# Joining the projection stages of a hybrid encoder layer per token tile, and an exponential over two PSUM banks

### What is the reference?

```python
def hybrid_layer(x, ...):                       # x (8, 2048, 1024) f32
    h = rms_norm(x, ln_mix_g)
    proj = h @ w_in                             # 1024 -> 1968 columns
    c_q, c_kv, k_pe, z, xbc, dt_raw = split(proj)   # 256, 128, 32, 512, 1024, 16
    # attention: 8 heads, q/k of 96 (64 + 32 rotary), v of 64
    q = rms_norm(c_q) @ w_uq;  kv = rms_norm(c_kv) @ w_ukv
    q, k = per-head rms_norm, rotary on the last 32
    attn = rms_norm(softmax(q k^T / sqrt(96)) v)
    # SSM: depthwise conv of 5 taps + silu on xbc, two chunked scans, gate silu(z)
    xs, B, C = split(silu(conv(xbc)))           # 512, 256, 256
    y = scan_fwd + scan_bwd + d_skip * xs       # chunks of 128 tokens
    ssm = grouped_rms_norm(y * silu(z))
    x = x + concat(attn, ssm) @ w_out
    return x + square(relu(rms_norm(x) @ w_up)) @ w_down    # 1024 -> 4096 -> 1024
```

### What was edited?

- Stage 1 now handles each token tile whole: x is loaded as float32, normalised on VectorE, transposed by TensorE, and all 1968 columns of w_in are projected. A step of the loop holds also one tile of z, two units (512 tokens x 128 channels) of xbc and two of the convolution. The whole of w_in is loaded before.
- The gated z and the convolved xbc go to DRAM (`zsc`, `xsc`) and are read back during attention, xs and B by transposing DMA.
- The inverse square roots of stage 1 are computed on VectorE from an integer estimate and two Newton steps, instead of ScalarE's square root and a reciprocal.
- Attention works on pairs of key tiles: `ps_l` is 2 buffers of two banks instead of 4 of one, `PT` 4 buffers of 1024 columns instead of 6 of 512.
- The set-up of the scans is done by steps inside attention; the output and the first MLP weights are loaded at the start of the scans.
- SBUF is laid out by explicit offsets.

```diff
-                            T.matmul(ps_l[step % NPL][:], lhsT=KT[0:96, h, tk(kt)], rhs=QT[0:96, h, qsl(qc)], start=True, stop=True).then_inc(p_L, 1)
-                        i = step - 3
+                        for b in range(2):
+                            ins = T.matmul(ps_l[step % NPL][:, b * 512:(b + 1) * 512], lhsT=KT[0:96, h, tk(2 * kp + b)], rhs=QT[0:96, h, qsl(qc)],
+                                           start=True, stop=True)
+                        ins.then_inc(p_L, 1)
+                    i = step - 2
...
+                        A.activation(PT[i % NPT][:], ps_l[i % NPL][:], AF.Exp, scale=96 ** -0.5).then_inc(a_E, 1)
```

The order of TensorE in the new stage 1, cut; step s handles x tile s, projections of tile s - 1, and the older z, X and C units:

```diff
+                for s in range(LAST + 1):
+                        for c in range(3):
+                            ins = T.transpose(psCT[:, tk(c)], cn[t % 2][:, tk(c)], ident_b[:])
...
+                        for dc in range(8):
+                            ins = T.transpose(psT[:, tk(dc)], xn[s % 2][:, tk(dc)], ident_b[:])
...
+                        x_unit(n)
...
+                        T.wait_ge(v_cT, t + 1)
+                            T.wait_ge(v_qn, t)
+                            T.wait_ge(v_Kn, t)
...
+                            ins = T.matmul(psL[:], lhsT=hT2[:, dc, ht(s)], rhs=wA[:, dc, :], start=dc == 0, stop=dc == 7)
...
+                        c_unit(n)
+                            ins = T.matmul(bank("Z", t)[:], lhsT=hT2[:, dc, ht(t)], rhs=wz[:, dc, :], start=dc == 0, stop=dc == 7)
+                        c_unit(n)
+                        x_unit(n)
```

VectorE in the same step, cut:

```diff
+                        V.tensor_copy(cT[t % 2][:].rearrange("p c k -> p (c k)"), psCT).then_inc(v_cT, 1)
+                        raw_evac(n)
+                        V.tensor_reduce(vb[s % 2][:, 3:11], scrq[:].rearrange("p (h d) -> p h d", d=96), AX.X, ALU.add).then_inc(v_redq, 1)
+                        V.tensor_reduce(ssk[t % 2][:], scrk[:].rearrange("p (h d) -> p h d", d=64), AX.X, ALU.add).then_inc(v_redk, 1)
...
+                        ins = V.tensor_scalar(hb[:], v_, EPS, 0.5, ALU.add, ALU.mult)
+                        v_then(V.tensor_scalar(tb[:].bitcast(I32), hb[:].bitcast(I32), 1, None, ALU.logical_shift_right))
+                        v_then(V.tensor_scalar(r_.bitcast(I32), tb[:].bitcast(I32), -1.0, RS_MAGIC, ALU.mult, ALU.add))
+                        for it in range(2):
+                            v_then(V.tensor_tensor(tb[:], r_, r_, ALU.mult))
+                            v_then(V.tensor_tensor(tb[:], tb[:], hb[:], ALU.mult))
+                            ins = V.scalar_tensor_tensor(r_, tb[:], 1.5, r_, ALU.subtract, ALU.mult)
...
+                        V.tensor_scalar(cn[s % 2][:, 0:256], psL[:, 0:256], rb[s % 2][:, 1:2], None, ALU.mult)
+                        V.tensor_scalar(xn[t % 2][:], xin[t % 2][:], rb[s % 2][:, 0:1], None, ALU.mult).then_inc(v_xn, 1)
+                        V.tensor_tensor(qr[t % 2][:], q3[:, :, 64:96], bc(rqk[:, 3:11], 32, 2, [128, 8, 32]), ALU.mult)
+                        V.tensor_tensor(Qtm[t % 2][:, :, 0:64], q3[:, :, 0:64], bc(rqk[:, 3:11], 64, 2, [128, 8, 64]), ALU.mult).then_inc(v_qn, 1)
+                        V.tensor_tensor(Ktm[t % 2][:, :, 0:64], psK[:].rearrange("p (h d) -> p h d", d=64), bc(rqk[:, 11:19], 64, 2, [128, 8, 64]),
+                                        ALU.mult).then_inc(v_Kn, 1)
+                        raw_evac(n)
+                        V.tensor_scalar(KT[0:64, :, tk(t)], KT[0:64, :, tk(t)], gqk[0:64, :], None, ALU.mult).then_inc(v_KT, 1)
```

More of the change, by code:

```diff
@@ L47, in build_nc, with at, region, take @@
         sem = lambda name: es.enter_context(nc.semaphore(name))
-        sb = lambda name, shape, dt=F32: es.enter_context(nc.sbuf_tensor("s_" + name, shape, dt))
+        KB = 1024
+        BASE = nc.sbuf_base + (-nc.sbuf_base) % 64
+        LIMIT = 204 * KB + 3 * KB + 512
+        def at(name, off, shape, dt=F32):
+            size = int(np.prod(shape[1:])) * (2 if dt == BF16 else 4)
+            assert off % 64 == 0 and off + size <= LIMIT, (name, off, size)
+            return nc.alloc_sbuf_tensor_at("s_" + name, shape, dt, offset=BASE + off)
+        def region(start, end):
+            place = [start]
+            def take(name, shape, dt=F32):
+                off = place[0]
+                size = int(np.prod(shape[1:])) * (2 if dt == BF16 else 4)
+                place[0] = off + size + (-size) % 64
+                assert place[0] <= end, (name, place[0] / KB, end / KB)
+                return at(name, off, shape, dt)
+            return take
         s_a, s_v, s_g = sem("a_own"), sem("v_own"), sem("g_own")
@@ L70, in bc @@
             return ap.unsqueeze(axis).to_broadcast(shape)
[L72 to L81, removed]
+        sbc = region(0, 6 * KB)
@@ new lines, in build_nc @@
+        pcol = sbc("pcol", [128, NCOL])
+        pbc = sbc("pbc", [128, NBC])
+        posi = sbc("posi", [128, NT], I32)
+        ident_f = sbc("ident_f", [128, 128])
+        ident_b = sbc("ident_b", [128, 128], BF16)
+        ones_b = sbc("ones_b", [128, 128], BF16)
+        ones_f = sbc("ones_f", [128, 128])
+        epsb = sbc("epsb", [128, 1])
+        dtx = sbc("dtx", [128, NT, 16])
+        QT = at("QT", 6 * KB, [128, 8, S], BF16)
+        KT = at("KT", 38 * KB, [128, 8, S], BF16)
+        Vt = at("Vt", 70 * KB, [128, NT, 8, 65], BF16)
@@ new lines, in build_nc @@
+        negu = sbk("negu", [128, 2, NT, 8])
+        eacs = sbk("eacs", [128, 2, NT, 8])
+        wsb = sbk("wsb", [128, 2, NT, 8])
+        cdec = sbk("cdec", [128, 2, NT, 8])
+        da_hi = sbk("da_hi", [128, 2, NT, 8], BF16)
+        da_lo = sbk("da_lo", [128, 2, NT, 8], BF16)
+        Tb16 = sbk("Tb16", [128, 2, 128], BF16)
+        Tm = sbk("Tm", [128, 2, 128])
+        nmask = sbk("nmask", [128, 2, 128], BF16)
+        dskipI = sbk("dskipI", [128, 8, 128], BF16)
+        gssm = sbk("gssm", [128, 4, 128])
@@ new lines, in build_nc, with yo_state, dve_state, pe4 @@
+        d_wo, v_mixS = sem("d_wo"), sem("v_mixS")
+        d_wup, d_wdn = [sem("d_wup0"), sem("d_wup1")], [sem("d_wdn0"), sem("d_wdn1")]
+        v_hT6, v_x1 = sem("v_hT6"), sem("v_x1")
+        with ExitStack() as ph5:
+            ps5 = lambda name, shape, dt=F32: ph5.enter_context(nc.psum_tensor("p_" + name, shape, dt))
+            sbw = region(O_B, 193 * KB)
+            ypart = hT[:].bitcast(F32).rearrange("p a (b c) -> p (a b) c", c=512)
+            state = [sbw(f"state{d_}", [128, 512]) for d_ in range(2)]
+            prevbf = [sbw(f"prevbf{d_}", [128, 512], BF16) for d_ in range(2)]
+            Et = [sbw(f"Et{i}", [128, 8, 128], BF16) for i in range(2)]
+            Mt = [sbw(f"Mt{i}", [128, 8, 128], BF16) for i in range(2)]
+            xsw = [sbw(f"xsw{i}", [128, 512], BF16) for i in range(2)]
+            t1s = [sbw(f"t1_{i}", [128, 512]) for i in range(2)]
+            yg = sbw("yg", [128, 512])
+            ynb = sbw("ynb", [128, 512], BF16)
+            scr5 = sbw("scr5", [128, 512], BF16)
+            ss5 = sbw("ss5", [128, NT, 4])
+            ps_zz = [ps5(f"ps_zz{i}", [128, 512]) for i in range(4)]
+            ps_cbtr = ps5("ps_cbtr", [128, 512])
+            ps_tr5 = ps_cbtr[:].bitcast(BF16)
+            ps_y = ps5("ps_y", [128, 512])
+            ps_st = ps5("ps_st", [128, 512])
+            ps_yo = ps5("ps_yo", [128, 512])
+            h8 = lambda ap: ap.rearrange("p (h d) -> p h d", d=64)
+            p_zz, a_Et, p_cb, v_Mt, p_y, a_yp = sem("p_zz"), sem("a_Et"), sem("p_cb"), sem("v_Mt"), sem("p_y"), sem("a_yp")
+            g_xsw, p_st, v_st, p_yo, v_t1 = sem("g_xsw"), sem("p_st"), sem("v_st"), sem("p_yo"), sem("v_t1")
+            g_prev, g_yadd, a_prev, v_yg, g_yg = sem("g_prev"), sem("g_yadd"), sem("a_prev"), sem("v_yg"), sem("g_yg")
+            a_s5, v_s5, a_yn, p_tr5 = sem("a_s5"), sem("v_s5"), sem("a_yn"), sem("p_tr5")
+            NU = 2 * NT
+            def yo_state(i, c, d_):
+                n = d_ * NT + i
+                T.wait_ge(g_xsw, n + 1)
+                if n > 0:
+                    T.wait_ge(v_st, n)
+                for g in range(2):
+                    ins = T.matmul(ps_st[:, g * 256:(g + 1) * 256], lhsT=B_tm[:, c, tk(g)], rhs=xsw[c % 2][:, g * 256:(g + 1) * 256], start=True, stop=True)
+                ins.then_inc(p_st, 1)
+                if i > 0:
+                    m = d_ * (NT - 1) + i - 1
+                    if d_ == 0:
+                        T.wait_ge(g_prev, i)
+                    else:
+                        T.wait_ge(a_prev, i)
+                    if m > 0:
+                        T.wait_ge(v_t1, m)
+                    for g in range(2):
+                        ins = T.matmul(ps_yo[:, g * 256:(g + 1) * 256], lhsT=BCt[:, 2 + g, tk(c)], rhs=prevbf[d_][:, g * 256:(g + 1) * 256], start=True, stop=True)
+                    ins.then_inc(p_yo, 1)
+            def dve_state(i, c, d_):
+                n, m = d_ * NT + i, d_ * (NT - 1) + i - 1
+                if i == 0:
+                    V.wait_ge(p_st, n + 1)
```

(196 more changed lines are left out.)

1548 lines of the change are left out of this document (631 added, 917 removed).

### Where does the old version spend its time?

One profiled execution on the slowest core, in us unless ns is written; L12 is line 12 of the kernel. 1 busy time (PEld: TensorE's weight loads), 2 busy tenths in 40 slices (PEclk: granted clock), 3 DMA queues, 4 the chain that ended last, 5 costly groups with the idle time before them and its releaser, 6 DMA issues.

```text
span 1334.1 us, 23752 instructions; the slowest of 8 cores (1325.7 to 1334.1 us)
## 1 busy us (share of the span) xinstructions
PE 1076.6 (81%) x7578; PEld 531.4 (40%) x7578; DVE 528.0 (40%) x876; ACT 584.2 (44%) x1269; POOL 385.9 (29%) x479
## 2 busy tenths in 40 slices
PE   1555469789999889897873327979999999999998
PEld 0222134344444334445771103534444444444443
DVE  2166641531111112323786653534261542614426
ACT  0143369779898833125893443641202112021120
POOL 6155543630000010002455430023315234152240
PEclk9688669989899989998995558989999999999999
DMA  9866523300000000004000007442122321232006
GB/s 134 97 98 100 88 41 48 49 2 2 2 2 2 2 1 0 1 0 64 2 2 1 1 0 158 127 81 46 32 33 44 53 32 32 33 47 49 1 1 252
DMA packets 76758, 58.75 MB, mean 44 GB/s; under 512 B 53728, under 2 KB 64224, under 8 KB 76640
## 3 DMA queue, kind: packets, MB, share of 16 engines
q0 software_dynamic: 20912, 27.76, 14.4%
q1 hardware_dynamic: 55728, 29.48, 10.1%
HBM read 64.01 MB, written 8.39 MB: 54 GB/s over the span
## 4 chain that ended last, share of the span: by engine, by line
PE 65%; ACT 8%; DVE 8%; issue 7%; POOL 5%; DMA 4%; SPq 2%; DVEq 0%; ACTq 0%; POOLq 0%
PE p_psU L1194 17%; PE p_psD L1206 17%; PE p_ps_o L521 8%; PE p_ps_l L511 8%; PE p_psX L706 4%; PE p_psC L697 3%; PE p_psZ L673 2%; POOL s_yg L1049 2%; ACT s_PT L563 2%; DMA s_xt<-x 1%; SPq L203 1%; DVE s_x L1135 1%; ACT s_scr L1118 1%; ACT s_scr L954 1%; DMA s_wA<-w_in 1%
## 5 line engine op out<-in xcount | busy, mean ns | idle before, releaser
L1224 DVE TENSOR_TENSOR s_x<-s_x,p_psD 128x512 f32<-128x512 f32 x256 | 175.9, 687 | 269.3 <-PE p_psD L1206 269.2
L563 ACT ACTIVATE s_PT<-p_ps_l 128x512 bf16<-128x512 f32 x512 | 254.5, 879 | 24.8 <-PE p_ps_l L511 22.2
L1215 ACT ACTIVATE s_rl<-p_psU 128x512 bf16<-128x512 f32 x128 | 76.4, 597 | 343.9 <-PE p_psU L1194 339.9
L1194 PE MATMUL p_psU<-s_hT,s_wup 128*128 128x512 bf16 x1024 | 224.2, 381 | 1.9 <-DVE s_hT L1130 1.9
L1206 PE MATMUL p_psD<-s_wdn,s_actT 128*128 128x512 bf16 x1024 | 222.3, 379 | 0.0
L511 PE MATMUL p_ps_l<-s_QT,s_KT 96*128 96x512 bf16 x512 | 198.9, 392 | 9.7 <-DMA s_QT<-s_Qtm 9.7
L1181 POOL TENSOR_TENSOR s_actT<-s_rl 128x512 bf16<-128x512 bf16 x128 | 132.9, 1039 | 121.7 <-ACT s_rl L1215 116.6
L521 PEld LDWEIGHTS p_ps_o<-s_Vt,s_PT 128*128 128x128 bf16 x2048 | 102.3, 98 | 133.2 <-issue 129.6
L521 PE MATMUL p_ps_o<-s_Vt,s_PT 128*128 128x65 bf16 x2048 | 148.3, 196 | 3.6 <-ACT s_PT L563 1.5
L1194 PEld LDWEIGHTS p_psU<-s_hT,s_wup 128*128 128x128 bf16 x1024 | 100.7, 98 | 124.0 <-issue 4.6
L1206 PEld LDWEIGHTS p_psD<-s_wdn,s_actT 128*128 128x128 bf16 x1024 | 100.0, 98 | 121.0
(11 more groups left out here) (213 smaller groups left out, 1445.8 us busy)
## 6 DMA issues: line engine op xcount, KB each, us to landing
s_xt<-x SPq DMA_DIRECT2D x16, 512.0 KB, 3.6
s_wup<-w_up POOLq DMA_DIRECT2D x8, 1024.0 KB, 10.8
s_wdn<-w_dn POOLq DMA_DIRECT2D x8, 1024.0 KB, 9.6
out<-s_x SPq DMA_DIRECT2D x16, 512.0 KB, 2.7
s_xb<-x POOLq DMA_DIRECT2D x16, 256.0 KB, 8.3
s_wB<-w_in POOLq DMA_DIRECT2D x8, 256.0 KB, 13.1
s_wo<-w_out POOLq DMA_DIRECT2D x8, 256.0 KB, 10.0
s_wB<-w_in POOLq DMA_DIRECT2D x8, 128.0 KB, 5.6
```

Of the source, the lines that this page charges most:

```text
L563: A.activation(PT[i % NPT][:], ps_l[i % NPL][:], AF.Exp, scale=96 ** -0.5).then_inc(a_E, 1)
L1194: ins = T.matmul(psU[iu % 4][:], lhsT=wup[sl][:, dc, tk(fc)], rhs=hT[:, dc, tb * 512:(tb + 1) * 512], start=dc == 0, stop=dc == 7)
L1215: A.activation(rl[iu % 2][:], psU[iu % 4][:], AF.Relu).then_inc(a_rl, 1)
L1224: V.tensor_tensor(x1[:, t, cs], x1[:, t, cs], psD[n % 4][:], ALU.add).then_inc(v_acc, 1)
```

### What were the times without the change?

| | us |
|---|---|
| median of 3 runs | 1333.66 |
| profiled execution, span | 1334.1 |
| stage 1, until the first attention matmul | 0 to 179.2 |
| attention | 179.2 to 473.4 |
| stage 3 | 473.4 to 610.5 |
| set-up of the scans | 610.5 to 622.0 |
| scans | 622.0 to 803.5 |
| output projection, residual, norm | 803.5 to 886.5 |
| MLP | 886.5 to 1334 |

### What did the forecast say?

The prediction took small-step latencies to bound stage 1, and TensorE stage 3 and attention. Its sum was 1334 - 14 - 20 - 11 - 14 = 1275 us; it predicted 1277 us, 1238 to 1320 in 8 of 10 cases.

### Faster or slower?

Faster: a run takes 6.0% less time than it did.

| | before | after |
|---|---|---|
| median, us | 1334.81 (4 runs) | 1253.62 (4 runs, 1253.19 to 1254.76) |
| ratio | 1 | 0.9395, 95% interval 0.9375 to 0.9415 |
| profiled execution, span | 1334.1 | 1252.1 |
| stages 1 and 3 (after: the joined stage) | 179.2 + 137.1 = 316.3 | 269.4 |
| attention | 294.2 | 274.5 |

The kernel is 6% faster. Some executions run slower, with a lower granted clock on the cores of one die (1431.2 us in one of the four before, which counts in the median of 1334.81 but not in the ratio, and two more of the kernel before and two in the experiments), and they are left out of every comparison.

A forecast was written before the change was run, and what follows sets the result against it.

The forecast's parts named there:

- The joined stage: Stages 1 and 3 run as one loop: predicted to end near 302 us instead of 316.3, 14 us saved.
- 13.5 us a tile: Joined stage: estimated loop through ScalarE's squares, the root, the scaled tiles and the next tile's transposes, against 14.6 for stage 1.
- fourteen steps after 80 us: Joined stage: fourteen full steps, 189 us, then four short ones, 22, and the tail through DRAM, 11.
- VectorE's 36.97 us: Stage 1: VectorE's time in the profile, divided by four to give 9.2 us a token tile.
- The weights ahead of the loop: Start of the joined stage: loading 9.4 MB of w_in lasts until about 80 us; VectorE waits in the third step.
- Attention: Attention: 274 instead of 294.2 us, 20 us saved, because the slow scaling during GpSimd's weight scaling goes.
- a wide exponential gives little: Attention: TensorE's 0.27 + 0.22 us a key tile stays, ScalarE merely kept pace, so wider exponentials alone save little.
- The set-up under attention: Before the scans: the SSD set-up of 11.5 us moves under attention, counted as 11 us in the sum.
- The wait for x behind the first MLP weights: Before the MLP: earlier weight loading removes the residual tile's 12.30 us wait, 14 us saved.
- The scans: Scans after attention: predicted to stay as they were, with no term in the sum.
- The way to the other side: Joined stage: TensorE's lower clock, 18 us a tile, stage 1 ending at 365 us, kernel 1340; chance of slower 0.07.

### Why was the prediction right, and where its steps were wrong?

The prediction said 1277 us, range 1238 to 1320; the kernel takes 1253.62 us. The direction and the range were right. The terms of the sum give 1275 us, and the sum missed by 21 us: one term was too small by 33 us, and two others, with opposite sign, took 10 of them back. So the number is closer than the account behind it.

- **Main cause of the outcome.** Stage 3 took 137.1 us by itself, TensorE busy in 126.74 of them, and the joined stage ends after 269.4 us where the two took 316.3. With the two stages joined, stage 3's matmuls lie under a loop, one token tile a step, that is set by the q projection, ScalarE's square and, for the most part, VectorE's chain of small operations. Three things show it. From step 3 to step 15 the chain of waits holds only one group of eight of stage 3's matmuls. One Newton step less in the root, 0.86 us of VectorE's work, took 0.80 us off each step and 15.1 us off the kernel. With four of the eight X matmuls left out, the two steps before the clock fell took 11.4 and 11.7 us, as against 11.5 and 11.7. With one matmul in place of each group of eight or five in stage 3 the kernel was even 17 us slower, 1270.39 us, but there the clock had fallen to 0.69.
- **The joined stage, forecast to save 14 us, saved 46.9.** This is the step that failed, in size. It forecast 13.5 us a tile and fourteen steps after 80 us, 189 us. A step takes 12.06 us, and from step 3 (78.7 us) to the beginning of step 16 (about 235 us) it is thirteen of them, 157 us. Of these 32 us, 13 x 1.44 = 19 are the size of a step and 13.5 are one step counted too many; they are the 33 us of the term. The rows that the forecast named were also misread: VectorE's 36.97 us in a stretch of 58.4 us were divided by four tiles, but ScalarE's squares of q, one a tile, show eight in it:

```profile
L316 ACT ACTIVATE s_scrq<-p_psQ 128x768 bf16<-128x768 f32 x8 | 6.5, 811 | 21.5 <-PE p_psQ L270 21.5
```

  Stage 1 alone took 7.3 us a tile, not 14.6, and VectorE 4.6, not 9.2. With stage 3's 1.9 us and 2.5 us for the root that gives 9.0 us of VectorE's work, where the forecast had 12 and the joined loop has 8.9 (106.30/12). The 13.5 us themselves were an estimate of the loop that gives no terms, so which part of it was too long stays open. Together the two stages had cost 15.9 us a tile (7.3 and 137.1/16 = 8.6), and the joined one costs 12.06.
- **The weights ahead of the loop, forecast to hold VectorE until about 80 us.** The time was right by luck, the reason wrong. The rate of one early load (1.7 MB in 14.04 us, 121 GB/s) was carried to all 9.4 MB. The transfers overlapped, the DMA engines were done by about 46 us, and VectorE never waited for the xbc weights. The loop reaches step 3 at 78.7 us because VectorE prepares weights for 13.9 us between the first steps and TensorE is at the lower clock there.
- **Attention, forecast to save 20 us, saved 19.7.** The agreement is luck. The prediction said that a wide exponential gives little, since TensorE with 0.27 + 0.22 us was the limit, and put the whole 20 us down to the GpSimd scaling. With the narrow loop put back, attention took 284.1 us, so about 10 us are the wide loop and about 10 the scaling that no longer runs beside the end of the first block: there four operations of VectorE had taken 13.89 us, which take 1.67 elsewhere. The step that failed is taking TensorE's back-to-back records for a limit. The kernel before, in a steady stretch:

```profile
273.20:336.20 63.00, 62.83 (x634) 31.22 (x634) 9.18 (x27) 61.05 (x124) 6.82 (x2) 0.95 0.01 2
```

  TensorE was busy for 62.83 of 63.00 us there and for 51.62 of 60.70 us in a steady stretch after, with the same matmuls in each pair of key tiles; ScalarE, busy for 61.05 of the 63.00, was as near to its limit. In three of the four blocks the wide loop saves about 4 us: 2 by ScalarE's pace, one exponential of 1024 columns in 0.955 us instead of two of 512 in 0.99, and 2 because the clock no longer falls between two blocks. That matmul busy time is a poor measure of closeness to the limit, because matmuls are pipelined, is what the Trainium skill says in "Trainium Kernel Development and Optimization", Performance Expectations; these two stretches agree.
- **The set-up under attention, forecast 11.5 us:** right.
- **The wait for x behind the first MLP weights, forecast 14 us, gave 8.2.** The wait of 12.30 us is gone, but TensorE was already busy for 17.18 of the 20.6 us around it, and now its matmuls lead the chain there. The stretch in the kernel before:

```profile
803.50:824.10 20.60, 17.18 (x80) 7.68 (x80) 3.33 (x5) 5.19 (x8) 1.74 (x2) 0.88 0.94 181
```

  The scans, forecast unchanged, took 4.2 us more; the MLP and output weights now load beside them, and one early chunk shows TensorE at the lower clock. That those are connected is argued from the trace and was not tested.
- **The way to the other side, TensorE idle often enough in the joined stage for the lower clock, 18 us a tile:** it did not come, the clock was 0.99. The danger was real, though, and its price too high: it came once TensorE's work was taken out. With half of the X matmuls left out the clock fell to 0.87 and a step took 13.7 us; with nearly all of stage 3's out, 0.69 and 13.72 us on average.

### What carries over to other kernels?

Count the tiles inside a stretch by an instruction that occurs once in each tile before dividing by them. When one stage waits on chains of small operations and another is bound by TensorE, joining them can make the second nearly free, and the price per step is then VectorE's chain: an operation in it counts at nearly full length (0.80 of 0.86 us here), while matmuls cost nothing until TensorE becomes the limit. Look how far off that is before counting on a second saving: with three small operations fewer, TensorE's matmuls were already on the chain in eight of twelve steps. An engine whose records touch without a gap is the limit only if the same work takes no less when its partner is made faster.

### What did the runs show of the hardware that was not expected?

Taking TensorE work out of a loop made it slower. From 675 to 357 matmuls in the same twelve steps the granted clock went from 0.99 to 0.69 and the steps from 12.06 to 13.72 us, with VectorE's busy time unchanged at 106 us.

An exponential of 1024 columns over two PSUM banks works, and in the steady part of attention it starts 0.92 and 0.99 us after the one before in turn, 0.955 on average. The chain of waits of the changed kernel there shows the pace and the cost of one wait:

```profile
360.55 0.81 ACT s_PT L756
361.36 0.04 issue
361.40 0.02 ACTq L755
361.42 0.05 issue
361.47 0.89 ACT s_PT L756
362.36 0.04 issue
362.40 0.02 ACTq L755
362.42 0.04 issue
362.46 0.82 ACT s_PT L756
```

Between two exponentials lie 0.10 us in which ScalarE does no work on the chain. That the saving comes from having half as many of these gaps is an argument, not shown: two exponentials of 512 columns on the same buffer take 0.99 us, so twice the width saves 0.03 us.

VectorE's operations took up to eight times as long beside GpSimd's scaling, 13.89 us for four against 1.67. And one block of attention ends without a fall of the clock when it works on pairs of key tiles, but not when it works on single ones, with the same matmuls: 1.00 in 21 of 24 joins on the eight cores against 0.83 to 0.91 in 22 of 24, over 20 us each.
